# Two-layer transformer trunk with experts: the last quad of a stage without a gather, the overflow path by single experts, and statistics by column halves

### What is the reference?

```python
def rmsnorm(x, g):
    x32 = x.astype(jnp.float32)
    y = x32 * lax.rsqrt(jnp.mean(x32 * x32, axis=-1, keepdims=True) + EPS)
    return (y * g.astype(jnp.float32)).astype(x.dtype)

for layer in range(DEPTH):          # DEPTH = 2
    ...
    h = rmsnorm(x, mix_norm_g[layer]) * (1.0 + sc1) + sh1
    y = even_mixer(h, ...) if layer % 2 == 0 else odd_mixer(h, ...)
    x = x + g1 * y
    h = rmsnorm(x, ffn_norm_g[layer]) * (1.0 + sc2) + sh2
    x = x + g2 * hierarchical_moe(h, ...)

# hierarchical_moe: 32 experts in 4 groups, the best group and then the two best experts in it for each token
def expert_block(args):
    xb, e = args
    return (jax.nn.silu(xb @ w_gate[e]) * (xb @ w_up[e])) @ w_down[e]   # 1024 -> 512 -> 1024
```

### What does the change do?

Three parts. First, the last quad of each stage is written out behind the loop on VectorE and ScalarE, and neither builds slots nor gathers nor spreads for a next quad; the counts that the semaphores are compared with follow (EP + 1 gathers of a stage become EP). Second, the overflow path takes one expert with 128 slots at a time in place of two with 64. Third, layer 1's first statistics are taken by halves of the columns, each half as soon as it has been added, and its projection begins on the half of h that VectorE writes; ScalarE's half is awaited before the second of the banks that are read from it.

```diff
-    SLOT2 = 64
-    EP2 = NE // 2
+    SLOT2 = P
...
+            def halves_statistics():
+
+                for u in range(4):
+                    h, t = divmod(u, 2)
+                    act.wait_ge(x_added, ADDS - 4 + u + 1)
+                    link(a.activation(XN[:, t, 4 * h:4 * h + 4, :].rearrange("p k q -> p (k q)"), X[:, t, h * HALF:(h + 1) * HALF],
+                                      ACT.Square, scale=D ** -0.5, accum_out=STAT[:, 4 * (1 - h) + t:4 * (1 - h) + t + 1]))
+                    if h == 0:
+                        link(a.activation(STAT[:, 4 + t:5 + t], STAT[:, 4 + t:5 + t], ACT.Identity, bias=EPSC[:, 0:1]))
+                    else:
+                        link(a.activation(STAT[:, 2 + t:3 + t], STAT[:, t:t + 1], ACT.Ln, scale=1.0, bias=STAT[:, 4 + t:5 + t]))
+                        a.activation(STAT[:, 2 + t:3 + t], STAT[:, 2 + t:3 + t], ACT.Exp, scale=-0.5).then_inc(norm_stat, 1)
...
             # ScalarE
-            for t in range(TB):
-                norm_statistics(2, t)
+            halves_statistics()
...
+                def quad(i, j, last=False):
...
+                    if not last:
+                        spread(n + 2, (j + 1) % 2)
...
+                with act.Fori(0, EP // UNROLL - 1) as i:
                     for j in range(UNROLL):
-                        n = i * UNROLL + (EP * L + j)
...
+                        quad(i, j)
+                for j in range(UNROLL):
+                    quad(EP // UNROLL - 1, j, last=j == UNROLL - 1)
...
             # VectorE: the same split; in its quad
+                    if not last:
                         dve.wait_ge(slot_step, st + 4)
                         v.tensor_scalar(POS[:, :, :], POS[:, :, :], -float(P), None, ALU.add).then_inc(slot_step, 1)
                         dve.wait_ge(slot_step, st + 5)
                         build_slots((j + 1) % 2, (slot_step, st + 5))
...
             # TensorE, in its quad
-                    pe.wait_ge(slots_built, i * (2 * UNROLL) + 2 * ((EP + 1) * L + j + 2))
-                    gather((j + 1) % 2, gathered)
+                    if not last:
+                        pe.wait_ge(slots_built, i * (2 * UNROLL) + 2 * (EP * L + j + 2))
+                        gather((j + 1) % 2, gathered)
...
             # TensorE, the overflow path
-                def widen_pair(bank, w, xt, done):
+                def widen_one(bank, w, xt, done):
 
                     for k in range(KD):
-                        for e in range(2):
-                            ins = mm(PS[e * SLOT2:(e + 1) * SLOT2, bank, :], xt[:, k, e * SLOT2:(e + 1) * SLOT2],
-                                     w[:, e, k * F:(k + 1) * F], k == 0, k == KD - 1, skip_group_check=True)
+                        ins = mm(PS[:, bank, :], xt[:, k, :], w[:, k * F:(k + 1) * F], k == 0, k == KD - 1)
                     ins.then_inc(done, 1)
...
             # TensorE, layer 1's start
             for t in range(TB):
                 turn_xn(2, t)
-            h_in_place(2, TB)
+            pe.wait_ge(h_dve, 2 * 2 + TB)
...
                 if u == 0:
 
-                    for w in range(4):
+                    for w in (0, 2, 1, 3):
+                        if w == 1:
+                            pe.wait_ge(h_act, 2 * 2 + TB)
                         project_T(w, wide(s), w * P, None, range(KD // 2))
```

More of the change, by code:

```diff
@@ L371, in wide, with expert_slab @@
             return place(n)[:, 0:KD * cols].rearrange("p (k n) -> p k n", k=KD)
+        def expert_slab(w):
+            return RINGT[:, w, 0:KD * F]
         def pair_slab(n):
@@ L393, in overflow_loads @@
                 with sp.Fori(0, ROUNDS) as r:
-                    with sp.Fori(0, EP2) as q:
-                        step = r * EP2 + q
+                    with sp.Fori(0, NE) as q:
+                        step = r * NE + q
                         sp.wait_ge(down_done, 2 * EP * (L + 1))
@@ L399, in overflow_loads @@
                         for w, src in enumerate((gate_src, up_src, down_src)):
-                            sp.dma_start(pair_slab(w), src[L, :, bass.ds(q * 2, 2), :]).then_inc(m["slabs"], 16)
-                sp.wait_ge(m["added"], 4 * EP2 * ROUNDS)
+                            sp.dma_start(expert_slab(w), src[L, :, bass.ds(q, 1), :].rearrange("p e n -> p (e n)")).then_inc(m["slabs"], 16)
+                sp.wait_ge(m["added"], 4 * NE * ROUNDS)
         @block.sync
@@ L759, in spread @@
                                      scale=SCALE[:, stage, k:k + 1], bias=SHIFT[:, stage, k:k + 1]).then_inc(xt_act, 1)
-                spread((EP + 1) * L + 1, 0)
+                spread(EP * L + 1, 0)
                 a.preload_act_table_set("exp_and_others")
-                with act.Fori(0, EP // UNROLL) as i:
-                    for j in range(UNROLL):
-                        n = i * UNROLL + (EP * L + j)
[L766 to L772, removed]
+                def quad(i, j, last=False):
+                    n = i * UNROLL + (EP * L + j)
+                    act.wait_ge(gate_done, n + 1)
+                    a.activation(TH[:, :], PS[:, 0, :], ACT.Tanh, scale=0.5).then_inc(tanh_done, 1)
+                    if not last:
+                        spread(n + 2, (j + 1) % 2)
+                    act.wait_ge(weights_turned, n + 1)
+                    a.copy(SWT[:, j % 2, :, :].rearrange("p t s -> p (t s)"), PS[:, 5, 0:TB * P]).then_inc(weightsT_ready, 1)
+                    act.wait_ge(hidden_turned, n + 1)
+                    a.copy(HIDT[:, :, :].rearrange("p k s -> p (k s)"), PS[:, 4, :]).then_inc(hiddenT_ready, 1)
+                with act.Fori(0, EP // UNROLL - 1) as i:
+                    for j in range(UNROLL):
+                        quad(i, j)
+                for j in range(UNROLL):
+                    quad(EP // UNROLL - 1, j, last=j == UNROLL - 1)
                 m = more[L]
@@ L778, in moe @@
                 with act.If(count > SLOT):
-                    with act.Fori(0, EP2 * ROUNDS) as step:
+                    with act.Fori(0, NE * ROUNDS) as step:
                         act.wait_ge(m["gate"], step + 1)
@@ L784, in moe @@
                         a.copy(HIDT[:, :, :].rearrange("p k s -> p (k s)"), PS[:, 4, :]).then_inc(m["copied"], 1)
-                    act.wait_ge(m["added"], 4 * EP2 * ROUNDS)
+                    act.wait_ge(m["added"], 4 * NE * ROUNDS)
             moe(0)
             a.preload_act_table_set("natural_log_exp_and_others")
-            for t in range(TB):
-                norm_statistics(2, t)
+            halves_statistics()
             act.dma_start(GATE[:, 1, :], b_ada[1, 5 * D:6 * D].partition_broadcast(P)).then_inc(gate_bias_in, 16)
@@ L1149, in moe @@
                 per = 7
-                base = (per * EP + 2) * L
+                base = (per * EP - 1) * L
                 build_slots(0, (slot_step, base))
@@ L1172, in moe, with quad @@
                     take_modulation(7)
[L1173 to L1185, removed]
+                def quad(i, j, last=False):
+                    n = i * UNROLL + (EP * L + j)
+                    st = i * (UNROLL * per) + (base + 2 + per * j)
+                    for t in range(TB):
+                        v.tensor_scalar(TMPB[:, t, :], SLOTNO[:, :], POS[:, t, 0:1], EXPW[:, t, 0:1],
+                                        ALU.is_equal, ALU.mult).then_inc(slot_step, 1)
+                        v.tensor_scalar(TMPC[:, t, :], SLOTNO[:, :], POS[:, t, 1:2], EXPW[:, t, 1:2],
+                                        ALU.is_equal, ALU.mult).then_inc(slot_step, 1)
+                    for t in range(TB):
+                        dve.wait_ge(slot_step, st + 2 * t + 2)
+                        v.tensor_tensor(SW[:, t, :], TMPB[:, t, :], TMPC[:, t, :], ALU.add).then_inc(weights_built, 1)
+                    if not last:
                         dve.wait_ge(slot_step, st + 4)
@@ L1190, in moe @@
                         build_slots((j + 1) % 2, (slot_step, st + 5))
[L1192 to L1206, removed]
+                    dve.wait_ge(tanh_done, n + 1)
@@ new lines, in quad @@
+                    v.scalar_tensor_tensor(out=T1[:, :], in0=TH[:, :], scalar=1.0, in1=PS[:, 0, :],
+                                           op0=ALU.add, op1=ALU.mult).then_inc(t1_done, 1)
+                    add_combined(i * (4 * UNROLL) + (4 * (EP + 1) * L + 4 * j))
+                    dve.wait_ge(t1_done, n + 1)
+                    dve.wait_ge(up_done, n + 1)
+                    v.scalar_tensor_tensor(out=HID[:, :, :].rearrange("p k q -> p q k"),
+                                           in0=T1[:, :].rearrange("p (q k) -> p q k", k=KF), scalar=0.5,
+                                           in1=PS[:, 1, :].rearrange("p (q k) -> p q k", k=KF),
+                                           op0=ALU.mult, op1=ALU.mult).then_inc(hidden_ready, 1)
@@ new lines, in quad @@
+                    if not last:
+                        spread(n + 2, (j + 1) % 2)
+                    for h in range(2):
```

(50 more changed lines are left out.)

### What did one profiled run look like?

The page is one execution under the profiler, slowest core; times in us unless marked ns, Lnnn a source line. Parts: engine busy times, 40 slices in busy tenths (PEclk is TensorE's granted clock), DMA queues, the critical chain, the costliest instruction groups (busy, mean ns, idle before and its releaser), DMA issues.

```text
span 1277.2 us, 14420 instructions
## 1 busy us (share of the span) xinstructions
PE 909.5 (71%) x5948; PEld 442.8 (35%) x5948; DVE 328.4 (26%) x874; ACT 158.8 (12%) x393; POOL 18.8 (1%) x66
## 2 busy tenths in 40 slices
PE   4999988664665757556779999984664846665647
PEld 2867553121212223121368654531212312121213
DVE  2188354202111111111121154622111111112022
ACT  1012421000000000000133244200000000000000
POOL 1001100000000000000000000000000000000000
PEclk9899999777878778787889999987877878788778
DMA  9999949999999999999994366699999999999996
GB/s 364 389 388 353 368 188 430 426 426 429 427 428 427 428 428 430 428 427 428 409 408 173 132 259 269 274 421 428 428 427 427 427 429 431 427 427 427 427 425 257
DMA packets 60584, 490.05 MB, mean 384 GB/s; under 512 B 7649, under 2 KB 8050, under 8 KB 38002
## 3 DMA queue, kind: packets, MB, share of 16 engines
q1 hardware_dynamic: 58048, 486.62, 91.6%
q10 hardware_dynamic: 2482, 2.64, 0.6%
HBM read 488.20 MB, written 1.05 MB: 383 GB/s over the span
## 4 chain that ended last, share of the span: by engine, by line
DMA 49%; PE 43%; SPq 3%; DVE 2%; issue 1%; ACT 1%; POOL 0%; ACTq 0%; DVEq 0%
PE psum L1337 42%; DMA weight_ring<-in_moe_w_up 18%; DMA weight_ring<-in_moe_w_down 17%; DMA weight_ring<-in_moe_w_gate 13%; SPq L426 2%; DMA weight_ring<-in_even_w_in 1%; SPq L488 1%; SPq L418 1%; PE psum L1394 1%; SPq L487 0%; DVE phase_region L1296 0%; PE psum L1848 0%; DVE phase_region L1322 0%; ACT phase_region L614 0%; ACT phase_region L758 0%
## 5 line engine op out<-in xcount | busy, mean ns | idle before, releaser
L1337 PE MATMUL psum<-weight_ring,phase_region 128*32 128x512 f32 (+1 forms) x3584 | 462.8, 678 | 327.3 <-DMA weight_ring<-in_moe_w_gate 143.3
L1337 PEld LDWEIGHTS psum<-weight_ring,phase_region 128*32 128x32 f32 x3584 | 136.3, 129 | 637.9 <-issue 619.7
L1337 PE MATMUL psum<-phase_region 128*128 128x128 f32 (+5 forms) x880 | 161.5, 346 | 4.6 <-DVE x_tokens L1146 1.7
L1337 PEld LDWEIGHTS psum<-phase_region 128*128 128x128 f32 (+2 forms) x880 | 104.5, 188 | 76.7 <-issue 56.9
L1337 PE MATMUL psum<-h_or_mix_T,weight_ring 128*128 128x256 f32 (+1 forms) x520 | 116.3, 383 | 6.0 <-DMA weight_ring<-in_even_w_in 4.3
L1337 PEld LDWEIGHTS psum<-h_or_mix_T,weight_ring 128*128 128x128 f32 x520 | 99.4, 196 | 20.6 <-DMA weight_ring<-in_even_w_in 4.8
L1337 PE MATMUL psum<-weight_ring,h_or_mix_T 128*128 128x512 f32 x224 | 99.8, 595 | 2.0 <-DVE h_or_mix_T L1025 2.0
L1205 DVE TENSOR_TENSOR phase_region<-psum,gate_rows 128x512 f32<-128x512 f32 x32 | 22.1, 692 | 240.2 <-PE psum L1337 240.2
L1198 DVE SCALAR_TENSOR_TENSOR phase_region<-phase_region,psum 128x512 f32<-128x512 f32 x16 | 16.9, 1057 | 225.1 <-PE psum L1337 225.1
L758 ACT ACTIVATE phase_region<-psum,shift,scale 128x128 f32<-128x128 f32 x72 | 27.1, 457 | 364.0 <-PE psum L1337 364.0
L1193 DVE SCALAR_TENSOR_TENSOR phase_region<-phase_region,psum 128x512 f32<-128x512 f32 x16 | 11.0, 688 | 238.0 <-ACT phase_region L767 238.0
(11 more groups left out here) (189 smaller groups left out, 426.1 us busy)
## 6 DMA issues: line engine op xcount, KB each, us to landing
weight_ring<-in_moe_w_gate SPq DMA_DIRECT2D x64, 2048.0 KB, 21.0
weight_ring<-in_moe_w_up SPq DMA_DIRECT2D x64, 2048.0 KB, 19.9
weight_ring<-in_moe_w_down SPq DMA_DIRECT2D x64, 2048.0 KB, 20.1
weight_ring<-in_w_ada SPq DMA_DIRECT2D x12, 3072.0 KB, 13.6
weight_ring<-in_w_ada SPq DMA_DIRECT2D x12, 1024.0 KB, 15.7
weight_ring<-in_odd_w_in SPq DMA_DIRECT2D x6, 2048.0 KB, 24.9
weight_ring<-in_even_w_in SPq DMA_DIRECT2D x4, 2048.0 KB, 19.7
weight_ring<-in_even_w_out SPq DMA_DIRECT2D x2, 2048.0 KB, 11.2
```

Source lines behind the costliest of these rows:

```text
L1337: return pe.matmul(out_, lhsT, rhs, start=first, stop=last, **kw)
```

### What were the times without the change?

| what | value |
|---|---|
| time, median of 3 runs (lowest, highest) | 1280.64 us (1279.72, 1281.18) |
| the profiled execution: its own time, its span | 1279.3 us, 1277.2 us |
| TensorE matmul busy | 909.5 us (71%) |
| VectorE, ScalarE busy | 328.4 us (26%), 158.8 us (12%) |
| moved by DMA | 490.05 MB, mean 384 GB/s |
| chain that ended last: DMA, TensorE | 49%, 43% |
| issues of expert weights (gate, up, down) | 64 each, 2048 KB each |

### What was predicted before the run?

The weight stream, some 410 to 430 GB/s, was taken to limit both expert stages. Gains of 0.4 + 1.0 (tails) + 0.9 (projection) = 2.3 us gave 1278.2 us, range 1274.0 to 1281.5.

### What happened to the run time?

Run time stayed within half a per cent, down by 0.32%.

| kernel | median (lowest to highest) | runs | ratio to before, 95% interval |
|---|---|---|---|
| before | 1280.76 us (1277.73 to 1282.97) | 13 | |
| changed | 1275.95 us (1273.76 to 1281.42) | 13 | 0.9968 [0.9956, 0.9981] |

The change makes the kernel faster by 0.32%, which is 4.1 us (2.4 to 5.6 us by the interval; the two medians lie 4.8 us apart). The profiled execution of the changed kernel took 1281.42 us, the longest of its 13, with a span of 1279.4 us; its head was already slow: layer 0's router logits began at 185.47 us, against 183.24 us before, in code that the change doesn't touch, and its mean granted clock of 0.860 was the lowest of the 13 (0.863 to 0.868 in the others).

What follows compares the result with a forecast made beforehand.

Steps and rivals of the forecast that it cites:

- The overflow path isn't entered, so its rewrite moves only code: Overflow path of the expert stages: the profile has no row of it, so rewriting it moves only code; no gain counted.
- The pause before the transposes stays, so earlier statistics gain nothing: Between the layers: TensorE's 5.86 us issue pause outlasts the ready rows, so no gain; unless shorter overflow code shrinks it, some 3 us.
- The projection starting on VectorE's half gains 0.9 us: Layer 1's projection: starting on VectorE's half of h, ready at 651.00 us, instead of at 652.01 us gains 0.9 us.
- Most of the 3.5 us of the skipped gather turns into a wait for the last quarter of the down weights: Tail of each stage: narrowing could start about 3.5 us earlier, but most of that becomes waiting for the last weight quarter.
- 0.4 and 1.0 us of it are left: Stage tails: of the 3.5 us from the skipped gather, 0.4 us remains in layer 0 and about 1.0 us in layer 1.
- The clock could fall in the emptier last quad: Last quarter and combine: half clock costs some 3 us per layer, giving 1284 us; chance of a slower time 0.11.

### Why was the prediction right and where it was wrong?

The main cause of the measured gain of 4.1 us (ratio 0.9968) is that a pause of TensorE between the two layers went, and it went by where code lies, not by what is executed. Before, TensorE stood still for 5.86 us between the last combine of layer 0 and the transposes for layer 1; with the change the pause is 2.97 us and ends with VectorE's normalised rows. Rewriting only the overflow path, which is never entered, cut it to 2.86 us and brought 0.22%. Leaving out only the last quad's gather cut it to 2.97 us and brought 0.23%, but with 16 matmuls put into the branch that is never entered the pause was 5.83 us again and the kernel took 1280.78 us, ratio 1.0004 (in its profiled execution a low clock at the projection's start cost 2.4 us as well, so that time isn't the pause alone). In every kernel a block of instructions starts to move 3.2 to 3.4 us after the combine's end. In the kernels with the long pause TensorE went on 2.5 to 2.6 us after that start; in the others it had started 0.3 to 0.7 us before it. That the target of the jump over the overflow code lay in a block not yet loaded is the reading that fits all of these; the block borders themselves weren't seen.

The Trainium skill states, in "Runtime: NRT & Kernel Launch", section "Instruction fetch mechanics", that a taken branch whose target isn't in the current window "forces a DMA fetch of the target page before execution can continue". The trace agrees: a block of 0.02 MB is moved inside the 5.86 us.

Point by point:

- *The overflow path isn't entered, so its rewrite moves only code.* Right, and moving the code was the largest term: with that rewrite alone the way from the combine to the projection fell by 3.2 us (11.17 to 7.99 us).
- *The pause before the transposes stays, so earlier statistics gain nothing; that it shrinks by some 3 us is only the lower end of the range.* This is the step that failed. The pause was read as a constant of the place, although the row said "issue" while the first normalised rows had been ready for 3 us. By the runs told above it hangs on where the code behind the branch lies: the shorter overflow path and the missing gather each shorten TensorE's code ahead of that place, and each alone cut the pause by some 3 us, so the two don't add.
- *The projection starting on VectorE's half gains 0.9 us.* Right in the traces: with only the earlier statistics and the projection begun on VectorE's half, the way from the combine to the projection fell from 11.17 to 10.14 us, though the time didn't move beyond its interval (ratio 0.9997); on top of the shorter overflow code it fell from 7.99 to 6.98 us, of which 0.24 us lies ahead of the transposes, where the statistics count.
- *Most of the 3.5 us of the skipped gather turns into a wait for the last quarter of the down weights.* Right in kind: that quarter was waited for 2.52 and 3.04 us where only the gather was left out, and when 3 MB less had to land the stage's end, from the last up matmuls to the combine, fell from 22.1 to 25.0 us to 19.66 and 18.20 us.
- *0.4 and 1.0 us of it are left.* Not borne out, and not settled. The times show no such gain: with the gather left out and the code kept in place the ratio was 1.0004 (0.999 to 1.0018), and the changed kernel with the gather put back took 1274.43 us against 1275.95 us, no difference that the intervals can tell. In the traces with only the gather left out, layer 0's end is 0.7 us shorter (22.21 and 22.23 against 22.93 us) and layer 1's between 0.8 us shorter and 0.7 us longer (22.10 and 23.56 against 22.86 us), while the kernels that keep the gather spread from 22.10 to 22.86 us there. In the changed kernel's trace both ends are longer, by 1.5 and 2.1 us. The row behind the 0.4 us, a weight load at 634.58 us put down to a DMA, was also read too closely: the same 0.27 us of idle stands before the groups of four weight loads ahead of it, so it shows only that the quarter was in by 634.58 us and not that it landed then. The group before it in that timeline:

```profile
634.15 0.16 PEld L1337 LDWEIGHTS psum<-weight_ring,phase_region 128*32 128x32 f32 x4 [0.27 <-issue]
```

- *The clock could fall in the emptier last quad.* It did in the profiled execution of the changed kernel: after waits of 3.19 and 4.23 us the last quarters ran at a granted clock of 0.55 and 0.50 and took 3.41 and 3.64 us in place of 1.92; layer 1's combine took 5.03 us in place of 3.96. That is 1.5 and 2.8 us, where the prediction put some 3 us per layer. After waits of 2.44 to 3.04 us in the two kernels that only leave out the gather (one of them padded) the last quarters took 1.92 us, so it isn't a cost of every execution. The Trainium skill, "TensorE: Matmul & The Clock Gate", Part 1, says that "the default state is throttled, and activity releases the throttle"; these rows agree.

The sum: on the way from layer 0's combine to the projection the shorter overflow path gave 3.2 us and the projection on VectorE's half 1.0 us, 4.2 us together; the changed kernel's own trace has 3.84 us there (11.17 to 7.33 us). With 4.1 us measured (2.4 to 5.6), about nothing is left for the stage ends, within that interval. The prediction had 2.3 us (off 1280.64 us that is 1278.3 and not 1278.2 us), of which 0.9 us came as foreseen and 1.4 us for the tails didn't show in the time; the pause, the largest term, wasn't in it. That the measured time lies in the stated range is owed to the remark that the pause might shrink, and in part to luck: a term that was left out was larger than the one that failed.

### What carries over to other kernels?

An idle time put down to issue right behind a branch is worth a test of its own: pad or shorten code that never runs, and see whether the pause moves, before any gain is credited to what was taken out of the work. Where the weight stream ends a stage, look for the landing of the last load before work is taken off the engine behind it: work that fits into that wait cost nothing here, and leaving it out lowered the clock in one profiled execution. A part of a change should be timed with the code behind it in its old place, or its gain may belong to the placement.

### What did the runs show of the hardware that was not expected?

- 16 matmuls that are never executed moved TensorE's pause behind one jump from 2.97 to 5.83 us, and the kernel's ratio to the kernel before was 1.0004 with them and 0.9977 without.
- One block of instructions starts to move 3.2 to 3.4 us after layer 0's last combine whether TensorE waits for it or not; where it waits, it goes on 2.5 to 2.6 us after the block's start.
- The end of the weight stream is drawn out: in the changed kernel the rate falls from some 400 GB/s at 1260 us to under 50 GB/s from 1264.0 us, and the last packets start at about 1265.2 us, 0.6 us before the last quarter starts (1265.83 us).
- The last quarter cost twice its time after waits of 3.19 and 4.23 us (3.41 and 3.64 us at a granted clock of 0.55 and 0.50), and 1.92 us after a wait of 3.04 us in a kernel that only leaves out the gather.
